# Encoder layer with mixture of experts, one core: x1 stored to the output ahead of time, final values accumulated onto it

### What is the reference?

```python
x = x + gate_a * rmsnorm(mix, g_post_mix[l])              # this is x1
h = rmsnorm(x, g_pre_ffn[l]) * (1.0 + scale_f) + shift_f
y = hierarchical_moe(h, ...)                               # two expert rows a token, weighted and summed
x = x + gate_f * rmsnorm(y, g_post_ffn[l])                 # the output
```

### Which lines change?

`x1` is stored whole (4 MB) to the output by the sync queue once 14 blocks of the experts have had their down product. In the tail VectorE adds the two result rows of every tile, two tiles ahead of the product, GpSimd adds none, and VectorE no longer adds `x1`: its product is the last operation on a tile. GpSimd issues the output's DMAs, with an accumulating store (`accum_op=ALU.add`) onto the `x1` rows that lie there.

```diff
--- before.py
+++ after.py
@@ -240,7 +240,7 @@
             sem(n) for n in ("xgT_mm", "xgT_a", "xgT_b", "gu_mm", "sg_ok", "hid_ok", "hidT_mm", "hidT_ok", "dn_mm", "yg_a", "yg_b"))
         y_put = [sem(f"y_put{i}") for i in range(2)]
         moe_done, y_in = sem("moe_done"), [sem(f"y_in{t}") for t in range(T)]
-        y_sum, y_root, yo_ok = [sem(f"y_sum{i}") for i in range(2)], *(sem(n) for n in ("y_root", "yo_ok"))
+        y_sum, y_root, yo_ok, x1_put = (sem(n) for n in ("y_sum", "y_root", "yo_ok", "x1_put"))
         out_put = sem("out_put")
 
         def unit(s):
@@ -351,13 +351,14 @@
             sp.wait_ge(h2_ok, T)
             sp.dma_start(h2_dram[P * T - P:P * T, :], h2[(T - 1) % 2][:, :]).then_inc(h2_saved[(T - 1) % 2], 16)
 
+            sp.wait_ge(dn_mm, 14)
+            sp.dma_start(out.rearrange("(t p) d -> p t d", p=P), x1[:, :, :]).then_inc(x1_put, 16)
+
             sp.wait_ge(moe_done, 1)
             both = y2_dram.rearrange("(c t p) d -> t p c d", c=2, p=P)
             for t in range(T):
                 sp.dma_start(yab[:, t, :, :], both[t]).then_inc(y_in[t], 16)
-            for t in range(T):
-                sp.wait_ge(yo_ok, t + 1)
-                sp.dma_start(out[P * t:P * t + P, :], yab[:, t, 1, :]).then_inc(out_put, 16)
+            sp.wait_ge(x1_put, 16)
             sp.wait_ge(out_put, 16 * T)
 
 
@@ -878,7 +879,7 @@
             load_table(ACT.Sqrt, 2)
 
             for t in range(T):
-                act.wait_ge(y_sum[t % 2], t // 2 + 1)
+                act.wait_ge(y_sum, t + 1)
                 square_sum(fst[:, t:t + 1], yab[:, t, 0, :], junk_x)
                 roots(fst[:, 8 + t:9 + t], fst[:, t:t + 1], D).then_inc(y_root, 1)
 
@@ -1317,17 +1318,16 @@
 
             def y_add(t):
                 dve.wait_ge(y_in[t], 16)
-                dve.tensor_tensor(yab[:, t, 0, :], yab[:, t, 0, :], yab[:, t, 1, :], ALU.add).then_inc(y_sum[0], 1)
-
-            y_add(0)
+                dve.tensor_tensor(yab[:, t, 0, :], yab[:, t, 0, :], yab[:, t, 1, :], ALU.add).then_inc(y_sum, 1)
+
+            for t in range(2):
+                y_add(t)
             for t in range(T):
-                y, o = yab[:, t, 0, :], yab[:, t, 1, :]
-                if t % 2 == 1 and t + 1 < T:
-                    y_add(t + 1)
+                if t + 2 < T:
+                    y_add(t + 2)
                 dve.wait_ge(y_root, t + 1)
                 link(dve.reciprocal(fst[:, 16 + t:17 + t], fst[:, 8 + t:9 + t]))
-                link(dve.scalar_tensor_tensor(o, y, fst[:, 16 + t:17 + t], gfin[:, :], ALU.mult, ALU.mult))
-                dve.tensor_tensor(o, o, x1[:, t, :], ALU.add).then_inc(yo_ok, 1)
+                dve.scalar_tensor_tensor(yab[:, t, 1, :], yab[:, t, 0, :], fst[:, 16 + t:17 + t], gfin[:, :], ALU.mult, ALU.mult).then_inc(yo_ok, 1)
 
 
         @block.gpsimd
@@ -1505,9 +1505,10 @@
             for u in range(2):
                 pool.wait_ge(y_put[u], 16 * n_pairs)
             pool.sem_inc(moe_done, 1)
-            for t in range(1, T, 2):
-                pool.wait_ge(y_in[t], 16)
-                pool.tensor_tensor(yab[:, t, 0, :], yab[:, t, 0, :], yab[:, t, 1, :], ALU.add).then_inc(y_sum[1], 1)
+            pool.wait_ge(x1_put, 16)
+            for t in range(T):
+                pool.wait_ge(yo_ok, t + 1)
+                pool.dma_start(out[P * t:P * t + P, :], yab[:, t, 1, :], accum_op=ALU.add).then_inc(out_put, 16)
 
 
 def constants():

```

### What did one profiled run look like?

How to read it: one execution, slowest core, us unless ns; L and a number is a source line. 1 busy time by engine, 2 the same in 40 slices (tenths; PEclk the granted TensorE clock), 3 DMA queues, 4 the chain that set the end, 5 groups by cost and what they waited for, 6 DMA issues and landing times. The chain is left out here.

```text
span 1007.4 us, 15052 instructions
## 1 busy us (share of the span) xinstructions
PE 848.8 (84%) x5436; PEld 571.8 (57%) x5436; DVE 509.7 (51%) x1124; ACT 317.4 (32%) x715; POOL 284.1 (28%) x354
## 2 busy tenths in 40 slices
PE   0689999999999897978899944899999989899900
PEld 0679999887756564648899943333333333333300
DVE  4696777331179888985777567111111111112148
ACT  1660012421078784864354320111111111111132
POOL 0140000000014348631110010255555535535221
PEclk9999999999999997998999966899999989999965
DMA  8801347731022120201112193439899999996475
GB/s 354 358 3 42 127 167 256 255 156 42 1 107 90 44 101 2 84 2 42 62 65 85 64 387 142 152 104 346 323 397 424 404 416 391 416 410 205 158 278 236
DMA packets 38580, 193.81 MB, mean 192 GB/s; under 512 B 11777, under 2 KB 11905, under 8 KB 25857
## 3 DMA queue, kind: packets, MB, share of 16 engines
q0 software_dynamic: 22464, 117.48, 29.7%
q1 hardware_dynamic: 16066, 75.67, 19.7%
HBM read 242.39 MB, written 24.12 MB: 265 GB/s over the span
## 5 line engine op out<-in xcount | busy, mean ns | idle before, releaser
L630 PE MATMUL ps<-wgu,xgT 128*64 128x512 f32 x832 | 190.2, 611 | 12.3 <-DMA wgu<-in_w_gu,ixg 10.2
L630 PEld LDWEIGHTS ps<-wgu,xgT 128*64 128x64 f32 x832 | 62.0, 141 | 136.2 <-issue 134.8
L1290 DVE COPY hidT<-ps 128x256 f32<-128x256 f32 x26 | 11.0, 424 | 175.8 <-PE ps L637 175.8
L650 PE MATMUL ps<-wd,hidT 128*64 128x512 f32 x416 | 95.0, 599 | 1.6 <-DVE hidT L1290 1.6
L368 PE MATMUL ps<-wh,hh 128*128 128x256 f32 x320 | 92.2, 288 | 2.2 <-DVE tmk L971 2.2
L369 PE MATMUL ps<-wh,hl 128*128 128x256 f32 x320 | 91.4, 286 | 0.0
L370 PE MATMUL ps<-wl,hh 128*128 128x256 f32 x320 | 91.3, 285 | 0.0
L1373 POOL COPY pb<-nsink 128x1 f32<-128x1 f32 x64 | 10.6, 203 | 248.3 <-PE ps L370 208.7
L1053 DVE TENSOR_SCALAR pb<-pb,asm 128x384 f32<-128x384 f32 (+4 forms) x128 | 80.0, 666 | 0.0
L368 PE MATMUL ps<-woh,mh 128*128 128x256 f32 x256 | 74.9, 293 | 4.2 <-ACT x L819 2.5
L768 ACT ACTIVATE pb<-pb,asm 128x385 f32<-128x385 f32 (+5 forms) x128 | 73.1, 578 | 4.0 <-POOL pb L1373 3.8
(11 more groups left out here) (209 smaller groups left out, 1657.6 us busy)
## 6 DMA issues: line engine op xcount, KB each, us to landing
adaC<-in_w_ada SPq DMA_DIRECT2D x16, 1024.0 KB, 6.5
wf<-in_w_in SPq DMA_DIRECT2D x9, 1024.0 KB, 5.0
adaA<-in_w_mix_ada SPq DMA_DIRECT2D x4, 2048.0 KB, 20.6
wgu<-in_w_gu POOLq DMA_DIRECT2D x4, 2048.0 KB, 15.6
yab<-y_dram SPq DMA_DIRECT2D x8, 1024.0 KB, 12.1
xs<-in_x SPq DMA_DIRECT2D x2, 2048.0 KB, 27.0
wof<-in_w_out SPq DMA_DIRECT2D x4, 1024.0 KB, 6.5
xb<-in_x SPq DMA_DIRECT2D x8, 512.0 KB, 4.2
```

Source lines behind the costliest of these rows:

```text
L630: mm = pe.matmul(ps[rows, u, :], xgT[u][:, k, rows], wgu[u + 2 * h][:, k, :], start=(k == 0), stop=(k == K - 1))
L650: mm = pe.matmul(ps[rows, 5 + i, :], hidT[u][:, k, rows], wd[u + 2 * h][:, k, 512 * i:512 * i + 512], start=(k == 0), stop=(k == 1))
L1290: dve.tensor_copy(hidT[u][:, :, :].rearrange("p k n -> p (k n)"), ps[:, 4, 0:FF]).then_inc(hidT_ok, 1)
```

### How fast was the old version?

| What | Value |
|---|---|
| time, median of 3 runs | 1003.7 us (1003.62 to 1004.75) |
| profiled execution: time, span | 1009.47 us, 1007.4 us |
| PE busy | 848.8 us, 84% of the span |
| DVE busy | 509.7 us, 51% |
| ACT busy | 317.4 us, 32% |
| POOL busy | 284.1 us, 28% |
| DMA | 193.81 MB moved, mean 192 GB/s |
| last result rows of the experts stored | 964.4 us after the span's start |
| last instruction of VectorE ends | 1004.4 us |

### What did the forecast say?

The prediction took VectorE to pace the tail and full DMA engines to leave the experts no room: 1003.7 + 9 - 5 = 1007.7 us, given as 1007.5 us, with a range of 998.5 to 1014.

### What happened to the run time?

New time over old: 1.015, so slower.

| | before | after |
|---|---|---|
| time, median | 1003.66 us (1002.74 to 1004.75) | 1022.92 us (1021.56 to 1025.01) |
| ratio | | 1.015, 95% interval 1.0114 to 1.0186 |
| span of the profiled execution | 1007.4 us | 1019.5 us |
| first expert matmul of the weights `wgu` | 634.1 us | 632.9 us |
| first load of result rows in the tail | 964.5 us | 971.1 us |

The changed kernel is slower. In the traces it loses 7.8 us in the experts and 5.5 us in the tail, 13.3 us together. Its experts begin 1.2 us earlier, so the spans differ by 12.1 us or 1.2%, which lies within the interval of the ratio; the quotient of the two medians, 1.019, lies just above it. The rest of the 19.3 us between the medians is not in the two traces: the profiled execution of before was 5.8 us longer than its median, and that of the changed kernel 1.4 us shorter than its own.

What follows compares the result with a forecast made beforehand.

Steps and rivals of the forecast that it cites:

- The store of x1 has no room in the experts and costs 9 us: Experts: 4.2 MB added at about 810 us take 10 us of full DMA engines; 9 us added to the forecast.
- weights that come 10 us later: Experts: TensorE already waits four times, 9.3 us in all, for weights; a 10 us delay is waited for nearly in full.
- VectorE sets the tail and could end 13 us earlier: Tail: VectorE sets the pace, ending at 1004.4 us; with cheaper products it could end near 991.5, 13 us earlier.
- The tail is 5 us shorter: Tail: VectorE's gain, limited by loads and accumulating stores sharing the DMA engines; 5 us taken off the forecast.
- the plain price: Tail: accumulating stores cost the same as plain ones; last rows land near 991 us and the end comes near 1000.
- twice the price: Tail: accumulating stores cost twice the plain price per byte; the end comes near 1005 us.
- The two terms: Experts and tail: 9 us added for the early store, 5 us taken off for the tail.

### Why was the prediction right in direction and wrong in the tail?

The forecast was 1007.5 us with a range to 1014; the kernel took 1022.9.

**The main cause.** The change adds DMA time in the experts, where the DMA engines are full already, and in the tail, where they become the limit by it. The early store of `x1`, 4.19 MB, put 10.2 us of all 16 engines into the experts while they were full with expert weights, and made that stage 7.8 us longer. The accumulating stores then took 22.1 us of the engines in the tail, where plain stores of the same bytes from the same queue took 10.3 us. The tail's 5.5 us are the balance of four parts, taken one after the other, each the difference between two kernels that differ in it (us, lengths of the tail in one profiled execution of each):

| part | tails compared | worth |
|---|---|---|
| all sums of expert rows on VectorE | 42.9, 41.2 | -1.7 |
| stores issued by GpSimd, still plain | 41.2, 44.4 | +3.2 |
| no sum with x1 on VectorE (nor in the output), plain stores, x1 stored early | 44.4, 39.6 | -4.8 |
| stores accumulate | 39.6, 48.4 | +8.8 |

What was gained on VectorE, 6.5 us, is given back nearly twice, by the price of accumulating above all. Tails of kernels that share this code repeat within 0.2 us (42.9 and 43.0 us without and with the early store alone; 48.4 and 48.2 us with the early store at its two places), so the early store has no part in the tail's loss.

**The store of x1 has no room in the experts and costs 9 us: right in size, the way to it only in part.** With this store alone added to the kernel before, the experts took 337.9 us instead of 330.4 (7.5 us more) and the kernel 1016.7 against 1008.0 us. Over all traces the four kernels with the store at that place took 337.8 to 338.4 us in the experts and the four without it there 327.8 to 330.4 us, 9.3 us less in the mean; the trace of the kernel before has the longest of these, so 7.8 us is rather too small. The prediction had weights that come 10 us later waited for nearly in full. They were not: the waits for expert weights grew from 10.2 to 15.4 us with the store alone, half of the 10.2 us of engine time, and from 9.4 to 16.4 us in the means of four. The other 2.3 us of the 7.5 were a new wait of 1.4 us before a down product, for which the profile names no cause, and 0.9 us more of TensorE's busy time (311.9 to 312.8 us). The lower clock behind the longest wait is therefore no large part of the loss; the kernel before has such a stretch, too. With the change the engines moved 417 to 430 GB/s between 810 and 840 us, about the 428 between 810 and 820 before, so bytes added here can only wait. By the Trainium skill, "DMA: Bandwidth & Descriptors", section "Specifications", the fabric's ceiling is 435 GB/s; the traces agree in stretches of 10 us (435 at most in all eight kernels between 600 and 970 us), while slices of 0.15 us, of a few packets each, show up to 452.

**VectorE sets the tail and could end 13 us earlier: right on its work, but it was no longer the limit.** The product fell from 3.1 to 1.28 us on the four tiles beside GpSimd's adds, and it did so too with nothing changed but the sums moved to VectorE. VectorE's busy time fell by 12.9 us over the kernel (509.7 to 496.8). The Trainium skill, "SBUF — State Buffer", section "Who interferes with whom", says that a VectorE instruction with two SBUF inputs contends with a GpSimd instruction that reads SBUF; the traces agree, 3.1 us beside the adds and 1.28 without. But with the sums moved alone the tail shortened by only 1.7 us, since `x1` is still added there. In the changed kernel VectorE waited 21.3 us for row loads, and its last product ended 37.5 us after the first load was issued, where 27 were thought possible.

**The tail is 5 us shorter: this step failed.** It came out 5.5 us longer, a miss of 10.5 us. The term had two faults. The first is the price of an accumulating store, put between one and two times a plain one, with the middle taken. The measured price is 2.15 times (22.1 to 10.3 us of all engines for the same 4.19 MB), above the upper bound. The second is the end of the tail, which was too early at either price. At the plain price the prediction had the last rows land 26.5 us and the kernel end 35.5 us after the first load is issued; with plain stores they were 28.0 and 39.6 us. At twice the price it had the end at 40.5 us, which is the bytes' time and little else; the changed kernel took 48.4 us.

Its loads and stores took 43.9 us of full engines together. They began 1 us after the first issue and ran dry for about 1 us near 1006.8 us. The last rows landed at 1003.1 instead of 987.6 us (32 instead of 23 us after the first load's issue), since stores that were given out meanwhile took engine time. With plain stores that is 28 us, so about 4 us of the later landing come from accumulating. The other 5 go with more stores beside the loads, five instead of three issued before the last landing. The first of them did not start sooner, as the prediction had it, but 13.3 instead of 12.2 us after the first load; those behind it followed faster. Only then could the last add, root and product follow, and of the three stores of 0.5 MB that were issued from 1006.1 to 1008.9 us the last packet ended near 1016.1. The prediction also left out that the stores change their queue: with GpSimd as issuer the span ends 3.2 to 3.5 us after the last packet, with the sync queue 0.8 to 0.9. That change of issuer made the tail 3.2 us longer, as measured with plain stores.

**The order in VectorE as a rival.** A product now waits in line behind the add, and so the load, of the tile two ahead. With the adds one tile ahead the tail took 49.8 us instead of 48.4, and the last rows landed 31.7 instead of 27.8 us after their issue: products that leave earlier start the costly stores while the loads still need the engines. By the Trainium skill, "DMA: Bandwidth & Descriptors", section "SWDGE vs HWDGE vs iDMA", software and hardware queues feed different internal queues of a DMA engine, which takes them in turn. The trace agrees in the rate: loads alone ran at about 415 GB/s and accumulating stores alone at about 200. Packets of 4 KB taken in turn from the two would by these rates give about 270 GB/s (an estimate), and where both were at work the trace shows about 275.

**The range.** The two terms as the pair of traces has them, 7.8 and 5.5 us, give 1017 us from the median before, already above 1014; with the 9.3 us of the mean over all traces it is 1018.5 us. The 4.4 us from there to the median of 1022.9 stay open. The kernel before had a median of 1008.0 us over 15 other runs on one chip (1003.9 to 1013.7), 4.3 us above the 1003.7 that the forecast started from, so part of the gap may be the spread of that kernel and nothing of the change; this is not shown.

**The place of the store.** With `x1` stored ahead of the experts, where the engines of the kernel before were busy to a quarter (0.28 and 0.25 between 622 and 642 us), the experts fell back to 329.0 us. But the first gather of token rows was issued while the store ran and was waited for 10.6 instead of 6.4 us, the experts began 5.6 us later, and the kernel took 1018.4 us. The 10 us of DMA time were hidden only in part there as well.

### What carries over to other kernels?

Price a change that moves work from an engine to DMA by the DMA share of each stage it touches: where the share was 1, the added 4.19 MB took 10.2 us of the engines and cost 7.5 to 9.3 us of time, 1.8 to 2.2 us a MB, although they were issued 160 us before the stage's end. An accumulating store cost 2.15 plain ones here: it saved a sum of 1.22 us on VectorE for 1.5 us more of all DMA engines per tile of 0.5 MB, and the early store it needs took 1.3 us more. So it can be expected to pay only where those engines idle; no kernel here shows such a case. A bound from summed bytes is a floor: add the chain behind the last landing, and the end that the issuing queue brings.

### What was not expected of the hardware?

- An accumulating store of 4 KB packets from SBUF to HBM ran at about 200 GB/s with nothing beside it and took 5.3 us of all engines a MB, against 2.5 us plain, in the same number of packets.
- After the last packet of an output store the span went on for 3.2 to 3.5 us where GpSimd had issued it and for 0.8 to 0.9 us where the sync queue had. What fills that time the traces do not name.
- The issue on GpSimd of an accumulating store took 0.86 us, that of a plain one 0.53 us.
- A single 4 MB store, alone in its queue, landed 28.5 us after its issue beside full loads: it got about a third of the engines' time (32.9% over 31 us).
